# Making part 2 of the modulation beside attention instead of in the opening

### What is the reference?

```python
def first_block(x, c, ada_w, ada_b, norm_mix, norm_ffn, w_in, ...):
    cond = jax.nn.silu(c)
    for l in range(DEPTH):
        mod = (cond @ ada_w[l] + ada_b[l])[:, None, :]          # 2048 x (6 * 2048)
        sh1, sc1, g1, sh2, sc2, g2 = jnp.split(mod, 6, axis=-1)
        h = rms_norm(x, norm_mix[l]) * (1.0 + sc1) + sh1
        x = x + g1 * hybrid_mixer(h, w_in[l], ...)
        h = rms_norm(x, norm_ffn[l]) * (1.0 + sc2) + sh2
        x = x + g2 * peer_ffn(h, ...)
    return rms_norm(x, norm_final)
```

### What was edited?

`AdaTiles` loses the two groups of part 2, with their loads, their adds, their sums on TensorE and the final bias add. `ModulationParts` beside attention is made for parts 2 and 3: 128 tiles of 512 columns in place of 64. VectorE adds ten tiles after every unit; TensorE sums an accumulator after units 2, 3, 4, 6, 8 and 10 and two more at the end. In unit 8 the bias is added to part 2 and its columns are turned to rows, which are stored at the end of the stage. Before, the turn and the store were at the beginning of attention.

```diff
--- before.py
+++ after.py
@@ -397,7 +397,7 @@
         self.added, self.summed, self.cols_ready = m.sem(name + "_added"), m.sem(name + "_summed"), m.sem(name + "_cols_ready")
         self.biased = m.sem(name + "_biased")
         self.row_ready, self.stored = m.sem(name + "_row_ready"), m.sem(name + "_row_stored")
-        self.n_add = self.n_sum = self.n_col = 0
+        self.n_add = self.n_sum = self.n_col = self.n_bias = 0
         self.tiles = len(self.starts) * KD
 
     def on_pool(self, pool, first=0, end=None):
@@ -451,13 +451,15 @@
         act.drain().then_inc(self.cols_ready, 1)
         self.n_col += 1
 
-    def add_bias(self, dve):
-
-        dve.wait_ge(self.cols_ready, len(self.starts))
-        c, n = self.starts[0] // P, len(self.starts) * self.PIECE // P
+    def add_bias(self, dve, first=0, end=None):
+
+        end = len(self.starts) if end is None else end
+        dve.wait_ge(self.cols_ready, end)
+        c, n = self.starts[first] // P, (end - first) * self.PIECE // P
         cols = self.st.mod_cols[:, c:c + n]
         dve.tensor_tensor(cols, cols, self.st.vec.col("ada_b", c, n), ALU.add).then_inc(self.biased, 1)
-        dve.wait_ge(self.biased, 1)
+        self.n_bias += 1
+        dve.wait_ge(self.biased, self.n_bias)
 
 
     def row_pe(self, pe, part):
@@ -863,7 +865,7 @@
 FIRST_COLUMNS = [[(0, 512)], [(512, 512)], [(1024, 512)], [(1536, 496), (DT0, 16)], [(3888, 512)]]
 
 
-OPEN_GROUPS, MID_GROUPS = 4, 2
+OPEN_GROUPS = 4
 OPEN_CHUNKS = 3
 
 
@@ -871,7 +873,6 @@
 
 
     WIDTH, SLOTS = 1024, 8
-    GROUPS = OPEN_GROUPS + MID_GROUPS
     ON_PE = 2
 
     def __init__(self, m, io, st, ctx):
@@ -884,7 +885,7 @@
         self.added, self.taken, self.summed = m.sem("ada_added"), m.sem("ada_taken"), m.sem("ada_summed")
 
     def pe_tiles(self, g):
-        return self.ON_PE if g <= OPEN_GROUPS else 0
+        return self.ON_PE if g < OPEN_GROUPS else 0
 
     def by_pe(self, n):
         g, k = divmod(n, KD)
@@ -908,12 +909,8 @@
         elif old >= 0:
             eng.wait_ge(self.added, self.dve_before(old + 1))
         rows = self.w[k * P:(k + 1) * P, :]
-        if g < OPEN_GROUPS:
-            src = rows[:, 0:2 * D].rearrange("p (s n) -> p s n", s=2)[:, :, g * CHUNK:(g + 1) * CHUNK]
-            dst = self.ring[:, b, :].rearrange("p (s n) -> p s n", s=2)
-        else:
-            c0 = 2 * D + (g - OPEN_GROUPS) * self.WIDTH
-            src, dst = rows[:, c0:c0 + self.WIDTH], self.ring[:, b, :]
+        src = rows[:, 0:2 * D].rearrange("p (s n) -> p s n", s=2)[:, :, g * CHUNK:(g + 1) * CHUNK]
+        dst = self.ring[:, b, :].rearrange("p (s n) -> p s n", s=2)
         eng.dma_start(dst, src).then_inc(self.loaded[b], 16)
 
     def add(self, dve, n):
@@ -1036,7 +1033,6 @@
         first_bank = {0: (0, 1), 1: (2, 3), 2: (4, 5), 3: (6, 0), 4: (1, 2)}
         per_group = OPEN_CHUNKS * KD // 2 // OPEN_GROUPS
         open_units, open_tiles = OPEN_CHUNKS * KD // 2, OPEN_GROUPS * KD
-        mid_tiles = MID_GROUPS * KD
         lead = OpeningWeights.HELD
 
         with nc.Block() as block:
@@ -1084,12 +1080,8 @@
                     while u < open_units and 7 * n >= 56 + 16 * u:
                         w.load(sp, u)
                         u += 1
-                for i in range(mid_tiles):
-                    ada.load(sp, open_tiles + i)
-                    if i % 2:
-                        w.load(sp, u)
-                        u += 1
-                assert u == w.COUNT
+                for v in range(u, w.COUNT):
+                    w.load(sp, v)
                 sp.wait_ge(bias_stored, 16 * 4)
 
             @block.vector
@@ -1204,24 +1196,12 @@
                         if k in low_after:
                             w.make_low(dve, u0 + 1 + low_after.index(k))
                 u = (OPEN_GROUPS - 1) * per_group + lead - 1
-                rest, mid = w.COUNT - u - 1, mid_tiles - ada.ON_PE
-                for i in range(mid):
-                    ada.add(dve, open_tiles + ada.ON_PE + i)
-                    if i == 0:
-                        w.make_low(dve, u)
-                        gains(OPEN_GROUPS - 1)
-                        u += 1
-                    if i == 3:
-                        column_low(6)
-                        column_low(7)
-                    while i > 3 and (w.COUNT - u) * (mid - 4) > (mid - 1 - i) * rest:
-                        w.make_low(dve, u)
-                        u += 1
-                assert u == w.COUNT
-                dve.wait_ge(ada.summed, ada.GROUPS)
-                k, c = 2 * KD, 8 * OPEN_GROUPS
-                dve.tensor_tensor(st.mod_cols[:, k:k + KD], ada.bank(OPEN_GROUPS)[:, c:c + KD],
-                                  st.vec.col("ada_b", k, KD), ALU.add)
+                w.make_low(dve, u)
+                gains(OPEN_GROUPS - 1)
+                column_low(2 * OPEN_GROUPS - 2)
+                column_low(2 * OPEN_GROUPS - 1)
+                for v in range(u + 1, w.COUNT):
+                    w.make_low(dve, v)
 
             @block.scalar
             def _(act):
@@ -1366,12 +1346,8 @@
                     for u in range((g - 1) * per_group, g * per_group):
                         multiply(u)
                     ada.reduce(pe, g)
-                ada.take(pe, OPEN_GROUPS)
                 for u in range((OPEN_GROUPS - 1) * per_group, w.COUNT):
                     multiply(u)
-                    if u == open_units + 5:
-                        ada.reduce(pe, OPEN_GROUPS)
-                ada.reduce(pe, OPEN_GROUPS + 1)
 
 
 def project_whole(nc, m, acts, kt, w, n, out):
@@ -1558,9 +1534,7 @@
         coef = m.sb(ctx, "branch_coef", [P, len(units), GROUP])
         part = m.sb(ctx, "branch_part", [P, GROUP, DH])
         rowok = m.sb(ctx, "cmp_row_ok", [P, 1])
-        mod = ModulationParts(m, io, st, ctx, "mod_third", (3,), piece=CHUNK, ring=4, acc=proj[:, :, 2032:2544])
-        mid_row = m.sb(ctx, "mod_mid_row", [KD, P])
-        mid_ready, mid_stored = m.sem("mod_mid_row_ready"), m.sem("mod_mid_row_stored")
+        mod = ModulationParts(m, io, st, ctx, "mod_mid", (2, 3), piece=CHUNK, ring=4, acc=proj[:, :, 2032:2544])
 
         qpair = attn[:, :, :].rearrange("p t (j g d) -> p t j g d", g=KV_HEADS, d=DH)
         qpair_ready, kv_turned = m.sem("query_pairs_ready"), m.sem("kv_turned")
@@ -1579,7 +1553,8 @@
             return N_CMP if br == 0 else (qt + 1) * P
 
 
-        CMP1, TURN, CMP2, SUMS = 2, 3, 4, (3, 6, 9)
+        CMP1, TURN, CMP2, SUMS, GAIN_ROW = 2, 3, 4, (2, 3, 4, 6, 8, 10), 8
+        part_pieces = D // CHUNK
         done, jobs_done = AT_START, []
         for first, second in AT_VALUES:
             jobs_done.append((done + first) // Columns.UNITS)
@@ -1621,8 +1596,6 @@
                     sp.dma_start(w1[:, kv, :, :], io["cmp_w1"][0, kv].rearrange("(k p) n -> p k n", p=P)).then_inc(w1_loaded[kv], 16)
                     sp.dma_start(w2[:, kv, :, :], io["cmp_w2"][0, kv].rearrange("(h p) d -> p h d", p=P)).then_inc(w2_loaded, 16)
 
-                sp.wait_ge(mid_ready, 1)
-                sp.dma_start(st.mod_dram[2 * D:3 * D].rearrange("(r p) -> r p", p=P), mid_row[:, :]).then_inc(mid_stored, 16)
                 before = AT_START + sum(a + b for a, b in AT_VALUES[:CMP2 + 1])
                 columns.on_sp(sp, before + columns.HELD - columns.at_sp)
                 sp.wait_ge(vc_ready, 1)
@@ -1635,7 +1608,7 @@
                 sp.dma_start(st.decay_sums_dram, prep.acs).then_inc(prep.acs_stored, 16)
                 sp.wait_ge(vblk_loaded, 16 * HEADS)
                 sp.wait_ge(prep.acs_stored, 16)
-                sp.wait_ge(mid_stored, 16)
+                mod.row_store(sp, 2)
 
             @block.tensor
             def _(pe):
@@ -1650,8 +1623,6 @@
                 pe.wait_ge(qpair_ready, 1)
                 turn_to_columns(pe, m.to_dve, st.ident[:, :],
                                 lambda j, tt: qpair[:, tt, j, :, :].rearrange("p g d -> p (g d)"), 8)
-                bank = m.to_dve.take(pe)
-                m.to_dve.put(pe.transpose(bank[0:KD, 0:P], st.mod_cols[:, 2 * KD:3 * KD], st.ident[:, :]))
                 columns.on_pe(pe, AT_START)
 
                 def scores(u):
@@ -1756,7 +1727,10 @@
                     if u - 1 in SUMS:
                         mod.on_pe(pe, ring)
                     prep.on_pe(pe, u)
-                mod.on_pe(pe, ring)
+                    if u == GAIN_ROW:
+                        mod.row_pe(pe, 2)
+                for _last in range(2):
+                    mod.on_pe(pe, ring)
 
             @block.scalar
             def _(act):
@@ -1796,7 +1770,8 @@
                     prep.on_act(act, u)
                 while columns.at_act < BESIDE_ATTENTION:
                     columns.on_act(act)
-                mod.on_act(act, ring)
+                for _last in range(2):
+                    mod.on_act(act, ring)
 
             @block.vector
             def _(dve):
@@ -1815,9 +1790,6 @@
                     bank = m.to_dve.get(dve)
```

(11 more changed lines are left out.)

### What did one profiled run look like?

One profiled execution on the slowest core, in us unless ns is written; L12 is line 12 of the kernel. 1 busy time (PEld: TensorE's weight loads), 2 busy tenths in 40 slices (PEclk: granted clock), 3 DMA queues, 4 the chain that ended last, 5 costly groups with the idle time before them and its releaser, 6 DMA issues. The chain is left out here.

```text
span 3655.0 us, 46514 instructions
## 1 busy us (share of the span) xinstructions
PE 3308.5 (91%) x18811; PEld 2594.7 (71%) x18811; DVE 2606.1 (71%) x3318; ACT 1266.7 (35%) x1467; POOL 414.2 (11%) x393
## 2 busy tenths in 40 slices
PE   7989878989889998999999979898999998999898
PEld 5756646788889998778777768666874674543676
DVE  5856768889999997678788854746446444894664
ACT  3323233334445554444444343312322111100333
POOL 0011101100121221133232100011000110000000
PEclk8889889999999999999999989999999999999899
DMA  9974367847989999899999765223645215442663
GB/s 358 379 274 139 115 224 285 314 167 251 330 322 353 363 362 362 322 371 382 369 376 379 274 205 195 80 76 108 216 162 190 67 31 147 138 154 94 220 222 150
DMA packets 294613, 870.30 MB, mean 238 GB/s; under 512 B 33584, under 2 KB 108436, under 8 KB 242432
## 3 DMA queue, kind: packets, MB, share of 16 engines
q1 hardware_dynamic: 257616, 670.64, 51.7%
q0 software_dynamic: 34320, 190.40, 13.6%
q10 hardware_dynamic: 2464, 6.29, 0.5%
HBM read 820.22 MB, written 46.38 MB: 237 GB/s over the span
## 5 line engine op out<-in xcount | busy, mean ns | idle before, releaser
L2489 DVE TENSOR_TENSOR expert_w_low<-expert_w,expert_w_high 128x2048 fp32r<-128x2048 f32 x256 | 585.5, 2287 | 151.1 <-ACT expert_w_high L2916 148.7
L2824 PE MATMUL bank<-h_halves,expert_w_high 128*128 128x384 f32 x2048 | 610.4, 369 | 61.7 <-DVE expert_w_low L2489 61.5
L2916 ACT ACTIVATE expert_w_high<-expert_w 128x2048 fp32r<-128x2048 f32 x256 | 490.4, 1916 | 443.7 <-DMA expert_w<-in_peer_v_dram 298.8
L294 DVE TENSOR_TENSOR weights_low<-weights,weights_high 128x1024 fp32r<-128x1024 f32 (+4 forms) x288 | 338.2, 1177 | 297.4 <-ACT weights_high L277 294.0
L2825 PE MATMUL bank<-h_halves,expert_w_low 128*128 128x192 f32 x2048 | 519.7, 254 | 0.0
L277 ACT ACTIVATE weights_high<-weights 128x1024 fp32r<-128x1024 f32 (+4 forms) x288 | 293.6, 1022 | 468.3 <-PE bank L322 385.2
L2824 PEld LDWEIGHTS bank<-h_halves,expert_w_high 128*128 128x128 f32 x2048 | 393.3, 192 | 72.5 <-DVE expert_w_low L2489 72.1
L2825 PEld LDWEIGHTS bank<-h_halves,expert_w_low 128*128 128x128 f32 x2048 | 399.6, 195 | 0.0
L2893 PE MATMUL bank<-expert_w_high,gated_acts_halves 128*128 128x512 f32 x512 | 203.0, 396 | 22.4 <-DVE expert_w_low L2489 22.1
L2895 PE MATMUL bank<-expert_w_high,gated_acts_halves 128*128 128x512 f32 x512 | 201.0, 393 | 0.0
L2894 PE MATMUL bank<-expert_w_low,gated_acts_halves 128*128 128x512 f32 x512 | 200.9, 392 | 0.0
(11 more groups left out here) (741 smaller groups left out, 6460.5 us busy)
## 6 DMA issues: line engine op xcount, KB each, us to landing
expert_w<-in_peer_u_dram SPq DMA_DIRECT2D x128, 1024.0 KB
expert_w<-in_peer_v_dram SPq DMA_DIRECT2D x128, 1024.0 KB
weights<-in_ada_w_dram SPq DMA_DIRECT2D x88, 512.0 KB, 9.2
weights<-in_w_out_dram SPq DMA_DIRECT2D x32, 1024.0 KB, 13.3
weights<-in_w_in_dram SPq DMA_DIRECT2D x32, 960.0 KB, 8.7
weights<-in_w_in_dram SPq DMA_DIRECT2D x32, 928.0 KB, 9.8
weights<-in_w_in_dram SPq DMA_DIRECT2D x56, 512.0 KB, 7.3
s_gates_w<-in_w_in_dram SPq DMA_DIRECT2D x56, 512.0 KB, 3.5
```

The costliest lines, as they stand in the source:

```text
L294: dve.tensor_tensor(self.low[:, u % self.UNITS_HELD, :, 0:n], self.buf[b][:, k:k + self.UNIT, 0:n], self.high[:, u % self.UNITS_HELD, :, 0 ...
L2489: dve.tensor_tensor(wl[:, n % RING, :], w_sb[:, n % RING, :], wh[:, n % RING, :], ALU.subtract).then_inc(wl_ready, 1)
L2824: pe.matmul(o[:, 0:2 * DENSE], uh[:, b, k, :], acts.both[:, k, :, 0:DENSE], start=(k == 0), stop=False)
L2916: act.activation(wh[:, n % RING, :], w_sb[:, n % RING, :], ACT.Copy).then_inc(wh_ready, 1)
```

### How long did it take before?

| | before |
|---|---|
| time, median of 3 runs | 3662.87 us |
| the profiled execution's own span | 3655.0 us |
| PE busy | 3308.5 us (91%) |
| DVE busy | 2606.1 us (71%) |
| ACT busy | 1266.7 us (35%) |
| mean DMA rate | 238 GB/s |
| DVE tiles of the opening's modulation (1024 columns) | 80 of 1283 ns, 6 of 748 ns |
| last of them starts at | 219.0 us |
| DVE tiles of part 3 beside attention (512 columns) | 60 of 751 ns, 4 of 486 ns |

### What did the forecast say?

TensorE was taken to pace the opening's tail, and VectorE's added tiles and load waits to outgrow its idle time beside attention. 12 + 8 + 3 = +23 us there, -7.5 us in the opening, about +15 us: 3678 us, range 3656 to 3697.

### Did it help?

New time over old: 1.015, so slower.

The kernel with the change has a median of 3723.55 us (3707.43 to 3732.71, four runs); the kernel before, run beside it, 3663.03 us. The ratio is 1.015, 95% interval 1.0116 to 1.0184: slower by 1.5%, 60.5 us where +15 us were forecast, and outside the stated range of 3656 to 3697 us.

A forecast was written before the change was run, and what follows sets the result against it.

The forecast's parts named there:

- The opening's gain: Opening's tail, paced by TensorE: 32 small matmuls (6.5 us) and one VectorE tile (1 us) leave, -7.5 us.
- The step that failed first: Attention, units 4 to 7: 6.5 us added per unit into 3.7 us of VectorE idle time, about +3 us each.
- A term left out: Attention, units 0 to 3: the forecast sum has no cost for them.
- The second step: Ten-tile blocks beside attention: with four ring slots and loads landing after 3.6 us, tiles five and nine each wait about 1 us.
- The third: Late attention: some +2 us in each of units 8 to 11, and +6 us more, partly hidden, after the last unit.
- That only the work counts: Theory B, beside attention: added vector work counts, load waits overlap TensorE waits; without loads about 10 us less; no chance given.
- That TensorE sets the pace: Theory C, attention: 16 more column sums, its waits and a lower clock; without loads within 5 us of after; no chance given.

The follow-up runs named there:

- the opening's half alone: Kernel before with part 2 taken out of the opening and computed nowhere, its columns holding the bias alone, attention as before: 3661.43 us against 3662.51 us, ratio 0.9989.

### Why was the prediction wrong?

**The main cause.** VectorE's queue beside attention became longer by 47.0 us of adds (145.07 to 192.09 us busy) and by 35.9 us of waits for its tiles' loads (10.1 to 46.0 us), and gave up only 17.2 us of waits for TensorE (61.4 to 44.2). The sum is 65.7 us of the 70.3 us that the stage grew; the rest is near a wait of 2.2 us for ScalarE ahead of the last bias add and, by an estimate, 2 us of the pauses of 0.10 us between adds that no load wait covers. The opening gave 6.5 us back, and the kernel went from 3663.03 to 3723.55 us. With the loads of the tiles left out the kernel took 3697.27 us; with the adds cut to a quarter of their width as well, so that VectorE's work was that of before, 3665.4 us beside 3667.76 us of the kernel before. So both halves, taken away together, take the loss away; of the stage's 70.3 us, 14.3 us stayed in the one execution that was profiled.

**The opening's gain, right in its place and size.** The prediction said that TensorE paces the opening's tail, that 30 vector tiles and 16.8 MB of loads beside it bring nothing, and that 32 small matmuls and one tile bring 7.5 us. Measured: 6.5 us, with VectorE's share of 180 to 200 us down from 19.77 to 8.58 us and TensorE as busy as before. In all six profiled executions without part 2 in the opening, attention's first instruction started 6.2 to 10.9 us earlier than in the kernel before, of which there is one. By itself the gain did not show in the kernel's time, though: with the opening's half alone the ratio was 0.9989 (0.9971 to 1.0007), 3661.43 us against 3662.51, and this interval holds both no gain and one of 6.5 us.

**The step that failed first: idle time read as room.** The prediction put 6.5 us of added queue time per unit into 3.7 us of idle time per unit, and got +3 us in each of units 4 to 7. These units grew by 28.8 us, 7.2 us each, where the prediction summed to 12. VectorE worked 17.7 us more and waited 12.2 us more for loads in them (added up over the waits in that stretch, of which the kernel before had none), and the waits for TensorE fell from 8.1 to 6.3 us only. So a unit got 7.5 us of added queue time, and 0.5 us of it went into idle time, not 3.7. Of the 12.6 us that VectorE idled in these four units before (3.1 us each, somewhat less than the 3.7 us taken), 8.1 us were those waits; the rest were pauses of 0.2 us and less between its instructions, which no tile can fill. The waits are not room either: VectorE waits for the values of unit u just behind the scores of unit u+1, and TensorE can only finish those values when these scores free a bank. Ten tiles ahead of the scores delay both sides alike. The trace after has it from the other side, in the second and third line here, among TensorE's waits in the stage:

```profile
PE bank L440 <- DVE projection_rows L429: 18.6, 1, 18.6
PE bank L1675 <- DVE scores L1812: 15.0, 3, 6.7
PE bank L2016 <- DVE scores L1805: 13.4, 1, 13.4
```

The kernel before has 2.4 us in each of those two, and 1.3 us in the first. The two longest waits of VectorE, ahead of unit 0 and in unit 3, kept their length (16.4 to 16.8, 13.5 to 14.6 us): the tiles stand behind them in the queue.

**A term left out: units 0 to 3.** They get ten tiles in place of eight, and the prediction's sum has nothing for them and gives no reason. They took 8.3 us more: 5.3 us of work and 8.8 us of load waits (10.1 to 18.9), less 6.2 us of waits for TensorE.

**The second step: the load waits were mis-sized.** The prediction said that only tiles five and nine of a block wait, 1 us each, because the ring has four slots and a load lands after 3.6 us. In fact most of the tiles from the fifth on wait, 0.2 to 1.4 us each in units 4 to 7, together 2.5 to 3.8 us in a block, and 46.0 us in 57 waits over the stage. The block of ten in unit 4 held the next scores back for 10.4 us; with the loads left out it was 8.1 us. A fifth slot took the waits to 20.1 us and the stage from 299.6 to 287.6 us. How strongly the ring paces the block shows where the adds were made narrow: 47.5 us less work, 34.8 us more load waits, 7.6 us more waits for TensorE, and a stage shorter by 6.6 us. The Trainium skill, page "DMA: Bandwidth & Descriptors", section "Anatomy of one DMA — SWDGE (gpsimd) path", gives about 2.0 us fixed and the bytes at 436 GB/s for one DMA that GpSimd issues; for the 256 KB of a tile that makes an estimate of 2.6 us. Here the traces differ: they show a median of 3.6 us and a least of 2.7 us before and 2.9 us after, so the measured figure is the one to size a ring by.

**The third: the stretch behind unit 8.** The prediction gave units 8 to 11 +2 us each and the tail +6, partly hidden, in all about +11. It is +33.2 us: 24.0 us of work, 14.8 us of load waits, about 9 us less waiting for TensorE, and the rest small waits, with 2.2 us for ScalarE the largest. From 417 us on, VectorE had no wait over 0.3 us in the kernel before but one of 2.7 us. At the end the added adds hide behind nothing: from 501.4 us to the end of the stage at 522.4 TensorE has only the eight matmuls of the last sum to do, and waits 18.6 us for it (the first line above), where it waited 1.3 us before.

**The rivals.** That only the work counts is out: without the loads the stage is 26.1 us shorter at the same work. That TensorE sets the pace is out as the main cause: with its 911 matmuls of the stage all there, but VectorE's time back at 144.56 us and no load waits, the stage took 243.6 us and the kernel its old time. TensorE was 12.3 us busier in that stage than in the kernel before (206.5 against 194.2 us); how much of the 14.3 us that stayed is due to that was not separated. The granted clock over the stage was 0.87 before and 0.77 after; it rose to 0.84 in that run, at the same TensorE instructions, where it was 0.77 with the narrow adds alone. So most of its fall came and went with VectorE's queue and the loads. What it adds by itself was not separated. The runs without loads also take 32.5 MB off the DMA queues; that TensorE got its own weights sooner by that explains little: its waits for them in the stage were 15.5 us before, 17.2 us after and 14.6 us with the loads and three quarters of the adds' width left out.

### What carries over to other kernels?

Before work is put into an engine's idle time, find what ends that idle time and whether the new work stands ahead of it in the queue: a wait for a partner that itself waits for this engine is no room. Count a block of tiles not at the sum of its instructions but at the slower of two: the instructions with the pauses between them, and the ring, which hands over as many tiles as it has slots in the time from the release of a slot to the landing of its next load. Work that lies beside a bottleneck can cost nothing where it is, and nearly in full where it goes.

### What did the runs show of the hardware?

The opening's half alone ended its stage 8.1 us earlier and had nothing left of it at the end of attention. TensorE's granted clock has a part in it: in this execution it was at half, the lower of its two levels (1.2 of 2.4 GHz), from 336 to 346 us, in the score products of a unit that the kernel before ran at full clock:

```profile
336.00:346.00 10.00, 10.00 (x22) 6.29 (x21) 9.52 (x19) 1.70 (x8) 2.15 (x4) 0.50 0.30 93
```

```profile
340.00:350.00 10.00, 9.69 (x46) 6.52 (x45) 9.23 (x20) 3.96 (x15) 2.15 (x4) 1.00 0.20 58
```

The first is that run, the second the kernel before. Sixteen score matmuls took 7.19 us in place of 3.72 us; TensorE had no pause of note just ahead in either. The eight matmuls of the next columns behind them took 6.28 us in place of 3.70 us. Together that is 6.1 us: VectorE's scores of unit 5 still came 5.2 us earlier than in the kernel before, those of unit 6 came 1.4 us later. Of the 8.1 us, 2.9 us had gone ahead of that in small pieces, and 1.6 us came back behind it. This is one execution of each, and what made the clock fall there was not found.

A vector add on 128 columns took 0.35 us where one on 512 took 0.75 us, so a quarter of the columns costs 47% of the time: 1.04 ns per column and 0.22 us whatever the width. By these two figures 1024 columns would take 1.28 us, and the opening's adds on 1024 columns took 1283 ns. The Trainium skill, page "VectorE: DVE Perf Modes", section "The TRN2 errata — SBUF-src ops pay a fixed extra latency per instruction", says that such instructions pay a fixed cost each; the trace agrees in kind.
